# Attention heads: the next head's first score product between the turns of queries and keys

### Which function is being tuned?

```
q = (rmsnorm(c_q) @ w_uq).reshape(B, S, 12, 64 + 32)
kv = (rmsnorm(c_kv) @ w_ukv).reshape(B, S, 12, 64 + 64)
s = (q_nope . k_nope + rope(q_rope) . rope(k_rope)) / sqrt(96)    # per head, 512 x 512
p = softmax(s, axis=-1)
attn = p @ v                                                      # per head, 512 x 64
branch = concat([attn, mem_out]) * silu(gate)
return x + branch @ w_out
```

### What does the change do?

In tile 0 of a head with turns, PE's order becomes: probability transposes, query turns, score product of the next head, key turns. The wait for POOL's rows stays ahead of the query turns; the wait for bank 4 moves with the key turns. On VectorE the row maximum of the next head's tile 0 moves ahead of kT_lo. No instruction is added or removed, and ScalarE, POOL and the DMAs keep their order.

```
-            def turn_head(stage, name, i, par, nth):
-
-                pe.wait_ge(sig("head_rows"), nth + 1)
-                for src, n in ((hq, "qt"), (hk, "kt")):
-                    b = claim(stage, name(n), i)
-                    for t in range(NT):
-                        m = turn(b, t * P, src[:, par, t, :], P, QK)
-                    m.then_inc(bank_full[b], 1)
+            def turn_head(stage, name, i, par, nth, n):
+
+                if n == "qt":
+                    pe.wait_ge(sig("head_rows"), nth + 1)
+                src = hq if n == "qt" else hk
+                b = claim(stage, name(n), i)
+                for t in range(NT):
+                    m = turn(b, t * P, src[:, par, t, :], P, QK)
+                m.then_inc(bank_full[b], 1)
...
                         if t == 0 and turn_next:
-
-                            turn_next()
+                            turn_next("qt")
                         if next_scores:
                             next_scores(t, bs).then_inc(bank_full[bs], 1)
+                        if t == 0 and turn_next:
+                            turn_next("kt")
...
-                if turns:
-                    head_low("kt", 1, kT_hi, kT_lo)
                 for t in range(NT):
                     if nxt:
                         row_max(stage, name, i, 1 - par, t, *nxt)
+                    if turns and t == 0:
+                        head_low("kt", 1, kT_hi, kT_lo)
                     if beside:
                         beside(t)
```

More of the change, by code:

```diff
@@ L1368, in _ @@
                       (lambda t, b: mem_scores(h + 1, t, b)) if h + 1 < M_HEADS else (lambda t, b: main_scores(0, t, b)),
-                      (lambda: turn_head(stage, lambda n: (n,), 0, h - 2, h - 2)) if h >= 2 else None,
+                      (lambda n: turn_head(stage, lambda n: (n,), 0, h - 2, h - 2, n)) if h >= 2 else None,
                       beside=None if h >= 2 else lambda t: kv_rows(1 + h, t) if t < NT else None)
@@ L1376, in two_heads @@
                           lambda t, b: main_scores(1 - par, t, b),
-                          lambda: turn_head("heads", lambda n: (par, n), i, par, h + 2))
+                          lambda n: turn_head("heads", lambda n: (par, n), i, par, h + 2, n))
             two_heads(0)
```

### What does the profiler show before the change?

The page is one execution under the profiler, slowest core; times in us unless marked ns, Lnnn a source line. Parts: engine busy times, 40 slices in busy tenths (PEclk is TensorE's granted clock), DMA queues, the critical chain, the costliest instruction groups (busy, mean ns, idle before and its releaser), DMA issues.

```text
span 1885.9 us, 26981 instructions
## 1 busy us (share of the span) xinstructions
PE 1860.2 (99%) x9678; PEld 1572.5 (83%) x9678; DVE 1139.6 (60%) x2013; ACT 922.0 (49%) x1827; POOL 178.1 (9%) x137
## 2 busy tenths in 40 slices
PE   8999999999999999999999999999999999999998
PEld 7788787877888888899999977888888889887987
DVE  5677677557443434557887876634444587556765
ACT  5765765453332324546768655323333364535551
POOL 0201202004000000400101003100000220001100
PEclk9999999999999999999999999999999999999999
DMA  6131214314233222313312124323222222320001
GB/s 200 45 108 41 76 45 157 112 68 156 89 108 115 90 89 90 89 46 90 91 45 67 46 81 143 112 90 115 106 89 89 90 101 93 117 101 1 1 0 45
DMA packets 116738, 162.02 MB, mean 86 GB/s; under 512 B 6085, under 2 KB 57251, under 8 KB 116643
## 3 DMA queue, kind: packets, MB, share of 16 engines
q1 hardware_dynamic: 115347, 156.04, 24.8%
q0 software_dynamic: 1296, 4.72, 0.7%
HBM read 158.64 MB, written 2.10 MB: 85 GB/s over the span
## 4 chain that ended last, share of the span: by engine, by line
PE 92%; DVE 4%; ACT 3%; DVEq 1%; issue 0%; ACTq 0%; DMA 0%; SPq 0%
PE psum L907 52%; PE psum L702 15%; PE psum L1081 8%; PE psum L667 4%; PE psum L1114 3%; PE psum L1344 2%; PE psum L853 1%; PE psum L940 1%; DVE arena L2275 1%; DVE z_lo L2199 1%; PE psum L1001 1%; PE psum L860 1%; PE psum L848 1%; ACT rn L1548 1%; ACT arena L1542 0%; PE psum L1188 0%
## 5 line engine op out<-in xcount | busy, mean ns | idle before, releaser
L2432 DVE TENSOR_TENSOR w_lo<-slot,w_hi 128x512 fp32r<-128x512 f32 x304 | 232.9, 785 | 352.7 <-ACT w_hi L1654 352.6
L1654 ACT CAST w_hi<-slot 128x512 fp32r<-128x512 f32 x304 | 185.4, 623 | 426.0 <-PE psum L907 410.5
L907 PE MATMUL psum<-f_lo,w_hi 128*128 128x512 f32 x528 | 205.4, 389 | 0.0
L907 PE MATMUL psum<-f_hi,w_hi 128*128 128x512 f32 x512 | 199.8, 390 | 1.4 <-DVE f_lo L2480 1.0
L907 PE MATMUL psum<-w_hi,hid_hi 128*128 128x512 f32 x512 | 199.5, 390 | 0.0
L907 PE MATMUL psum<-w_hi,hid_lo 128*128 128x512 f32 x512 | 199.2, 389 | 0.0
L907 PE MATMUL psum<-w_lo,hid_hi 128*128 128x512 f32 x512 | 199.2, 389 | 0.0
L907 PE MATMUL psum<-f_hi,w_lo 128*128 128x512 f32 x512 | 199.2, 389 | 0.0
L3056 POOL TENSOR_TENSOR res<-rn,gb 128x1024 f32<-128x1024 f32 x16 | 46.2, 2888 | 838.5 <-DVE rn L2420 632.5
L907 PEld LDWEIGHTS psum<-f_lo,w_hi 128*128 128x128 f32 x528 | 99.1, 188 | 20.5 <-issue 0.2
L907 PEld LDWEIGHTS psum<-f_hi,w_hi 128*128 128x128 f32 x512 | 96.1, 188 | 22.9 <-DVE f_lo L2480 1.8
(11 more groups left out here) (388 smaller groups left out, 4376.1 us busy)
## 6 DMA issues: line engine op xcount, KB each, us to landing
slot<-in_w_mlp SPq DMA_DIRECT2D x128, 512.0 KB, 5.7
slot<-in_w_ssd SPq DMA_DIRECT2D x32, 512.0 KB, 5.8
slot<-in_w_hgrn SPq DMA_DIRECT2D x32, 512.0 KB, 6.7
slot<-in_w_ssd_out SPq DMA_DIRECT2D x16, 512.0 KB, 6.0
slot<-in_w_gate SPq DMA_DIRECT2D x16, 512.0 KB, 5.4
gb<-in_w_ssd SPq DMA_DIRECT2D x8, 512.0 KB, 7.9
slot<-in_w_hgrn_out SPq DMA_DIRECT2D x8, 512.0 KB, 5.8
slot<-in_w_mla SPq DMA_DIRECT2D x8, 512.0 KB, 5.3
```

What stands on the lines that cost most here:

```text
L907: m = pe.matmul(psum[:, bank[c], cols or slice(0, width)], a, m_, start=opens and k == 0 and n_pass == 0, stop=closes and k == KD - 1 and ...
L1654: act.copy(w_hi[:, k, :], as_k(slot_of(stage, n))[:, k, :]).then_inc(high_made, 1)
L2432: dve.tensor_tensor(w_lo[:, k, :], as_k(slot_of(stage, n))[:, k, :], w_hi[:, k, :].bitcast(F32), ALU.subtract).then_inc(low_made, 1)
```

### How fast was the old version?

| | us |
|---|---|
| median of 3 runs | 1889.48 (1889.4 to 1890.23) |
| the profiled execution's own time | 1887.8 |
| its span, first to last instruction | 1885.9 |
| PE busy | 1860.2 (99%) |
| PE weight loads busy | 1572.5 (83%) |
| DVE busy | 1139.6 (60%) |
| ACT busy | 922.0 (49%) |
| POOL busy | 178.1 (9%) |

### What was predicted before the run?

TensorE was taken to bound the kernel, busy 1860.2 of 1885.9 us. Terms of 4.05 + 0.35 + 0 gave +4.4 us, 1892.2 profiled; with 1.7 for the median, 1893.9, range 1891.2 to 1896.3.

### What happened to the run time?

Run time stayed within half a per cent, up by 0.33%.

| | us |
|---|---|
| the kernel before, median of 10 runs | 1889.44 (1887.74 to 1891.10) |
| the changed kernel, median of 10 runs | 1896.30 (1892.17 to 1898.21) |
| ratio, 95% interval | 1.0033 (1.0025 to 1.0041) |
| profiled execution, before and after | 1887.8 and 1892.17 |
| their spans | 1885.9 and 1890.2 |

The change makes the kernel slower by about 0.3%. The two profiled executions are 4.3 to 4.4 us apart, the medians 6.9. The rest of the second goes with TensorE's clock, as far as the profiles reach.

A forecast was written before the change was run, and what follows sets the result against it.

The forecast's parts named there:

- The wait that goes: In a loop head on PE, the key turns' 0.25 us wait for bank 4 goes.
- Start of the key turns: In a loop head on PE, the key turns start at 1773.76, after the score product.
- the value product's load: Tile 0's value product on PE waits for kT_lo to free bank 4; its load comes at 1775.86.
- Its price: Tile 0's value product ends later by 0.45 us a head; nine heads, 4.05 us.
- The first three heads: Two memory heads and first main head, where key turns wait longer: +0.35 us in the first, 0 in the others.
- The row maximum: On VectorE, the first row maximum fits ahead of kT_lo by 0.04 us; priced at 0.
- The sum: Whole kernel: 4.05 + 0.35 + 0 = +4.4 us, ends +3.1 and +6.0; profiled execution 1892.2, median 1893.9.
- A: Rival: the wait for bank 4 goes and nothing replaces it, up to -3.2 us, 1886.3; chance 0.06.
- Rival B: On VectorE, the row maximum delays kT_lo by 0.15 to 0.25 us a head, +6 to +7, 1896; chance 0.09.
- C: Rival: waiting value products lose less than listed and first heads win some back, +1 to +3 us, 1891.5; chance 0.13.
- The last term: The median of the runs lies 1.7 us above the profiled execution, so 1892.2 becomes 1893.9.
- Rival D: TensorE's granted clock falls to 0.50 in each of nine heads, +15 us, 1909; chance 0.02.

The follow-up runs named there:

- The second set: The changed kernel timed again with no edit, 6 runs: 1894.05 us, ratio 1.0029 to the kernel before.
- the longer bunch: Runs of the unedited changed kernel that took 1896.3 to 1898.2 us, with a mean granted clock of 0.995 to 0.997.
- the kernel with both moves: The changed kernel with tile 0's value product behind tile 2's scores and ScalarE's exponential of tile 2 ahead of kT_hi: 1886.86 us, ratio 0.9992.

### Why was the prediction right?

*The wait that goes.* Right: the key turns load without idle time. *Start of the key turns:* worked out 1.60 us into the head (1773.76 - 1772.16), measured 1.57. *kT_hi* 2.23 and 2.21; *kT_lo* 2.85 and 2.83; *the value product's load*, 0.16 behind kT_lo's end, 3.70 and 3.68. The chain was right link by link, within 0.03.

*Its price.* 0.45 a head was taken, between 0.42 (by the listed length of a product that waits) and 0.51. The second main head and the eight loop heads lost 0.53, 0.51, and then 0.39 to 0.44: together 3.9 where 4.05 stood. The two dearer ones were the shortest before (8.96 and 8.97 against 9.03 to 9.08), with no wait listed ahead of their key turns, so there was none for the change to take away. The load's idle time was put at 0.5 to 0.7 and is listed at 0.80.

*The first three heads.* Taken +0.35, 0 and 0; measured +0.41, -0.02 and -0.05. As worked out, the second and third had room for the score product within their wait.

*The row maximum.* "It fits by 0.04": by the prediction's own count the next instruction could start 0.24 after the scaling's start, at 1777.22, and kT_lo starts at 1777.27. So it fits, by 0.05, and costs nothing; taking it away again left the loop heads as they were. The same edit without PE's order cost 0.9 a head: VectorE's idle time before kT_lo, the cover named in the prediction, is there in the kernel before too, but the maximum can use it only where the scores come ahead of the keys.

*The sum.* +4.4 forecast, +4.3 between the spans, 1892.2 forecast for the profiled execution and 1892.17 measured. The median is another matter: 1893.9 was forecast, 1896.30 came in the first set, on the very end of the range of 1891.2 to 1896.3 and outside the forecast's own 1892.6 to 1895.5. That it still lies in the range is luck, since what lifted it isn't in the sum. The second set, 1894.05, is close to the forecast.

*The rivals.* A needed kT_lo 0.7 earlier than the chain gives it. It fell, and the kernel with both moves shows what it took: not a faster chain, but two readers moved out of its way, one of which the prediction had not seen to matter (it had the exponential's reader "behind the value product", which holds only as long as that product is late itself). Rival B was shown elsewhere; C didn't come.

*What was mis-sized.* The last term: that the median stands 1.7 above the profiled execution, taken over from the kernel before. For the changed kernel it stood 4.1 above in the first set (1896.30 - 1892.17) and 1.3 in the second (1894.05 - 1892.74): six of ten runs lay in the longer bunch in the one, two of six in the other. Rival D had the clock, but as a fall in each of nine heads at 15 us; what the profiles of two long executions show is one fall of 6.8 us in the first two turning heads, at about 3. The row that spoke against D (1721 to 1730 at 1.00) covered that very place, but came from one execution of the other order. The prediction's own sign of D, a clock of 0.50 between 1712 and 1830, is missing in the first profile after the change and there in two of the four others.

Nine value products in a row, each with a wait of about 0.4 on PE, stand in a stretch of 83 us at 1.00 (the last row of the first window above). The Trainium skill (TensorE: Matmul & The Clock Gate, A second HAM failure mode: psum-queue depth-cycling) tells of a kernel in which PE, cycling through PSUM banks, idles briefly between groups of products so often that the clock oscillates. For these heads the trace doesn't agree.

### What carries over to other kernels?

Before moving a producer later to fill a gap, list everything that waits for its result, by bank and by queue, and place each on the clock: here the gap was 0.25, and the first follower had next to no slack. Once one follower is out of the way, look for the next before counting the gain, and judge a reordering on one engine together with the order it meets on the others: the same swap on VectorE cost 0 or 0.9 a head. And take a kernel's time from many executions: one profile, of the kernel before or after, doesn't show what the clock does in the others.

### What did the runs show of the hardware?

Two executions of the same program, with PE busy for the same 6.13 of 6.83 us at the same place, went on at 1.00 and at 0.50; of the 19 runs of the changed kernel ten took 1895.6 us or more, all at mean clocks of 0.997 or less, and the two of these that were profiled hold the fall at 1718 to 1726 us. A stage that keeps its clock in one profile need not keep it in the next.
